# Two mixers of a decoder trunk: their attention interleaved with the input and output projections, other PSUM banks, other loops of evacuation

### What does this kernel compute?

```python
hn = rms_norm(x, attn_norm_g[l])
(q, kc, vc, ks, vs, kw, vw, gt, u, v, pin, bg, cg, hin) = jnp.split(hn @ w_in[l], offs, axis=-1)   # 1024 x 2188
ya = nsa_mixer(q, kc, vc, ks, vs, kw, vw, sigmoid(gt), ...)     # 3 branches of attention, 4 heads of 64
#      o = g0 * softmax(q kc') vc  +  g1 * softmax(q ks') vs  +  g2 * softmax(q kw') vw
#      kc, vc: blocks of 32 tokens -> matmul 2048x128 -> gelu -> matmul 128x64; q, kc, ks, kw normed and rotated
yb = u * (tril(sgu_w) @ rms_norm(v) + sgu_b)                    # SGU, 128 x 128 per head
yc = ((windowed mean of pin) - pin) @ pool_w * pool_scale       # windows 2, 4, 8, 16
yd = bg * causal_conv3(cg * hin, conv_w)
y  = concat(rms_norm(ya), rms_norm(yb), rms_norm(yc), rms_norm(yd))
x  = x + y @ w_out[l]                                           # 1024 x 1024
x  = x + FFN(rms_norm(x))                                       # dense SwiGLU, or experts
```

### What does the change do?

The work is the same but for `keep_warm`, which is gone from both mixers. Every engine's stream is put into a new order. The bands (`dlt_psum`) and the compression matmuls (`hid_psum`) go behind unit 6 of the input projection, the transposes of q and k behind unit 7, on other banks and with `zs` and `gq` as new places for the convolution's operands and for q and the bands' result. The output projection goes to banks 0 to 3, and each of its four units is cut in two parts of 12 matmuls that stand between the steps of the attention; the last two parts (chunks 0 and 1, those of the attention itself) and the transposes of the new x close the stage. ScalarE and VectorE make the parts of y (`split_hi`, `split_lo`) in four, two and two chunks.

```diff
-OUT_HALF = (1, 0, 0, 1)
+OUT = ((0, 1), (1, 1), (0, 0), (1, 0))
+PROB_BANKS = ((4,), (4, 7), (4,), (4, 5))
+SCORE_BANKS = ((2,), (6, 7), (5,), (6, 7))
+ATTN_OUT = ((2, 0), (2, 256), (5, 0), (6, 0))
...
@@ ScalarE, mixer(L): input projection, then attention
-                for c in range(5):
-                    for n in (2 * c + 3, 2 * c + 4): round_unit(act, units[n], in_words(n))
...
+                for c in range(3):
+                    round_unit(act, units[2 * c + 3], in_words(2 * c + 3))
+                    evacuate(c)
...
+                    round_unit(act, units[2 * c + 4], in_words(2 * c + 4))
+                for j in range(2):
+                    act.wait_ge(dlt_psum, 2 * L + j + 1)
+                    nc.scalar.copy(dlt[:, j], bank[6 + j][0:HD, :].rearrange("p (g s) -> p g s", g=2)).then_inc(dlt_ready, 1)
+                round_unit(act, wout[0])
+                evacuate(3)
+                round_unit(act, wout[1])
...
+                evacuate(4)
+                round_unit(act, wout[2])
...
                 k = 3 * L + 1
+                probs(0)
+                for m, done in ((2, 1), (1, 5), (3, 6)):
+                    act.wait_ge(mix_done, 6 * L + done)
+                    for t in range(NT):
+                        square_y(t, m)
+                split_hi(k, k, Y_ORDER[0:4])
+                probs(1)
...
                 copy_probs(0)
-                for i in (1, 2):
-                    probs(i)
-                    copy_probs(i)
+                split_hi(k, k, Y_ORDER[4:6])
...
+                round_unit(act, wout[3])
+                copy_probs(1)
+                probs(2)
+                copy_probs(2)
                 probs(3)
                 copy_probs(3)
-                split_hi(k, k, Y_ORDER[0:6])
...
                 split_hi(k, k, Y_ORDER[6:8])
-                round_unit(act, wout[3])
...
@@ VectorE, mixer(L): behind the input projection
+                normalise(1, 3, 6 * L + 1)
+                scores(1)
+                split_lo(k, k, Y_ORDER[0:4])
...
+                normalise(3, 4, 6 * L + 3)
...
+                split_lo(k, k, Y_ORDER[4:6])
...
                 attend(0)
-                attend(1, normalise_others)
+                rest_unit(dve, wout[3])
+                scores(2)
+                attend(1)
+                scores(3)
                 attend(2)
-                split_lo(k, k, Y_ORDER[0:6])
                 attend(3)
...
@@ TensorE, mixer(L): behind the input projection
+                def out_part(n, chunks, first=False, last=False, ends=False):
...
+                    for c in chunks:
+                        pe.wait_ge(xTl_ready, turned(k, c))
+                        j = c - 4 * h
+                        for t in range(NT):
+                            mm = three_passes(bank[2 * b + t][:, :], xTh[:, c, t * P:(t + 1) * P], xTl[:, c, t * P:(t + 1) * P],
+                                              wh[:, j, :], wl[:, j, :], first and c == chunks[0], last and c == chunks[-1])
...
+                scores(1)
+                turn_y(k, Y_ORDER[0:4], 6 * L + 2)
...
+                pe.wait_ge(xTl_ready, turned(k, Y_ORDER[3]))
+                out_part(0, (4, 5), first=True)
... (compression scores)
+                turn_probs(0)
+                out_part(2, (2, 3))
+                attend(0)
+                turn_y(k, Y_ORDER[4:6], 6 * L + 4)
... (transposed compression probabilities)
+                out_part(0, (6, 7), ends=True)
... (compression output)
-                attend(0, lambda: scores(2))
-                attend(1, lambda: scores(3))
...
-                attend(2, lambda: keep_warm(3, 1))
-                keep_warm(4, 1)
-                attend(3, turn_others)
-                for n in product(WOUT[L], W_OUT_UNITS, k, lambda n, t: bank[4 + 2 * (n // 2) + t], lambda n: FB,
-                                 lambda n: OUT_HALF[n]):
-                    if n == 0:
-                        turn_y(k, Y_ORDER[6:8], 4 * L + 4)
-                    if n == 2:
-                        turn_x(3 * L + 2, 0)
+                turn_probs(1)
+                pe.wait_ge(co_done, 2 * L + 2)
+                scores(2)
+                pe.wait_ge(a_done, 4 * L + 1)
+                attend(1)
+                scores(3)
+                pe.wait_ge(a_done, 4 * L + 2)
+                out_part(1, (4, 5), first=True)
+                turn_probs(2)
+                attend(2)
+                out_part(3, (2, 3))
+                pe.wait_ge(a_done, 4 * L + 3)
+                turn_probs(3)
+                attend(3)
+                out_part(1, (6, 7), ends=True)
+                turn_y(k, Y_ORDER[6:8], 6 * L + 6)
+                out_part(2, (0, 1), last=True, ends=True)
+                out_part(3, (0, 1), last=True, ends=True)
+                turn_x(3 * L + 2, 0)
```

More of the change, by code:

```diff
@@ L363, in xT_bank @@
         def xT_bank(k, c):
-            return bank[(3, 0, 1, 2)[c // 2] if is_y(k) else 2 + c // 2][:, (c % 2) * S:(c % 2 + 1) * S]
+            first = ((2, 3, 4, 5), (7, 1, 0, 3), (4, 5, 6, 7))[k % 3][c // 2]
+            return bank[first][:, (c % 2) * S:(c % 2 + 1) * S]
         def turned(k, c):
@@ L612, in mixer, with evacuate @@
                 act.wait_ge(x_rstd, 2 * L + 1)
-                for c in range(5):
-                    for n in (2 * c + 3, 2 * c + 4):
-                        if n < W_IN_UNITS:
-                            round_unit(act, units[n], in_words(n))
+                wout = [Unit(WOUT[L] + n) for n in range(W_OUT_UNITS)]
+                def evacuate(c):
                     act.wait_ge(used, WIN[L] + min(2 * c + 2, W_IN_UNITS))
@@ L643, in mixer @@
                                    bank[[6, 7, 5][j]][0:HD, :].rearrange("p (h s) -> p h s", h=2)).then_inc(qkT_ready, 1)
-                for j in range(2):
-                    act.wait_ge(dlt_psum, 2 * L + j + 1)
-                    nc.scalar.copy(dlt[:, j], bank[j][0:HD, :].rearrange("p (g s) -> p g s", g=2)).then_inc(dlt_ready, 1)
+                act.wait_ge(gelu_in, L + 1)
+                nc.scalar.activation(hz[:], hy[:], ACT.Exp, scale=-2.0 * GELU_C).then_inc(gelu_e, 1)
+                evacuate(4)
+                round_unit(act, wout[2])
                 def probs(i):
@@ L665, in square_y @@
                                          accum_out=ssy[:, t, m:m + 1]).then_inc(y_sq, 1)
[L667 to L671, removed]
+                    squares[0] += 1
+                    act.wait_ge(y_sq, 8 * L + squares[0])
                 def copy_probs(i):
@@ L865, in mixer, with rest @@
                     rest_unit(dve, units[2])
-                for n in range(SPL, W_IN_UNITS):
+                wout = [Unit(WOUT[L] + n) for n in range(W_OUT_UNITS)]
+                def rest(n):
                     rest_unit(dve, units[n], in_words(n))
[L868 to L875, removed]
                 def scores(i):
@@ L903, in mixer @@
                 V.tensor_reduce(ss[:, :, 0:6], tmp[:], AX_X, ALU.add).then_inc(qk_ss, 1)
-                dve.wait_ge(s_lay[L], LAY_LOADED)
-                link(V.tensor_scalar(g6[:, 0:NH, :], g6[:, 0:NH, :], HD ** -0.5, None, ALU.mult))
+                rest(6)
+                dve.wait_ge(sguT_psum, L + 1)
+                tt(sgT[:], bank[4][:, :].rearrange("p (g t) -> p g t", g=NH), bc(C("triu"), 1, NH),
+                   ALU.mult).then_inc(sguT_ready, 1)
                 dve.wait_ge(kdT_psum, L + 1)
@@ L912, in mixer @@
                     for hi in range(2):
-                        src = bank[4][half, :].rearrange("p (j n a two) -> p j n a two", j=2, n=16, two=2)[:, :, hi:hi + NCMP, :, s]
+                        src = bank[5][half, :].rearrange("p (j n a two) -> p j n a two", j=2, n=16, two=2)[:, :, hi:hi + NCMP, :, s]
                         dst = kvb[half, :, 8 * hi:8 * hi + 8, 0:NCMP].rearrange("p j a n -> p j n a")
@@ L922, in mixer @@
                 settle(a, b, c)
+                dve.wait_ge(s_lay[L], LAY_LOADED)
+                if L == 0:
+                    dve.wait_ge(s_tables, 16)
+                link(V.tensor_scalar(g6[:, 0:NH, :], g6[:, 0:NH, :], HD ** -0.5, None, ALU.mult))
                 qf = qk[:].rearrange("p t h d -> p t (h d)")
@@ L928, in mixer @@
                     i.then_inc(qk_ready, 1)
+                rest(8)
+                dve.wait_ge(v_rstd, 2 * (L + 1))
                 for t in range(NT):
@@ L959, in mixer @@
                 rest_unit(dve, wout[1])
+                dve.wait_ge(pr_ready, 10 * (L + 1))
+                z = pr[:, :, CG:CG + GW]
+                link(tt(z, z, pr[:, :, HIN:HIN + GW], ALU.mult))
+                settle(*[tt(zk[j], z, bc(cw[:, j, :], 1, NT), ALU.mult) for j in range(2)])
+                tt(zk[2], z, bc(cw[:, 2, :], 1, NT), ALU.mult).then_inc(z_ready, 1)
+                scores(0)
+                dve.wait_ge(poolY_psum, L + 1)
+                tt(xn[:, :, 2 * GW:3 * GW], bank[0][:, :].rearrange("p (t d) -> p t d", t=NT), bc(psc[:, :], 1, NT),
+                   ALU.mult).then_inc(mix_done, 1)
```

(123 more changed lines are left out.)

197 lines of the change are left out of this document (57 added, 140 removed).

### Where does the old version spend its time?

How to read it: one execution, slowest core, us unless ns; L and a number is a source line. 1 busy time by engine, 2 the same in 40 slices (tenths; PEclk the granted TensorE clock), 3 DMA queues, 4 the chain that set the end, 5 groups by cost and what they waited for, 6 DMA issues and landing times.

```text
span 1489.4 us, 19263 instructions
## 1 busy us (share of the span) xinstructions
PE 1468.1 (99%) x6898; PEld 1220.0 (82%) x6898; DVE 1144.0 (77%) x940; ACT 946.4 (64%) x832; POOL 56.1 (4%) x79
## 2 busy tenths in 40 slices
PE   7999999999999999999999999999999999999998
PEld 5888888888888878888888888888888888888886
DVE  4565455555566688888888889888888888888887
ACT  5435443443534477777777777777777777777774
POOL 2002000000010000000000000000000000000000
PEclk9969999999996999999999999999999999999999
DMA  9726565555530379999999999999999999999994
GB/s 357 218 84 174 187 199 182 196 190 177 176 123 29 127 278 377 375 372 390 381 318 389 378 360 397 366 342 387 380 371 363 392 376 323 392 370 352 411 399 160
DMA packets 194875, 440.06 MB, mean 295 GB/s; under 512 B 7208, under 2 KB 9504, under 8 KB 194704
## 3 DMA queue, kind: packets, MB, share of 16 engines
q1 hardware_dynamic: 191088, 426.40, 78.5%
q0 software_dynamic: 3744, 13.08, 3.7%
HBM read 433.16 MB, written 6.29 MB: 295 GB/s over the span
## 4 chain that ended last, share of the span: by engine, by line
PE 94%; DMA 3%; DVE 2%; ACT 1%; issue 0%; SPq 0%; DVEq 0%
PE bank L387 28%; PE bank L389 28%; PE bank L388 28%; DMA raw<-in_w_in 3%; PE bank L1550 2%; PE bank L1435 1%; DVE wlo L354 1%; PE bank L1503 1%; PE bank L1378 1%; PE bank L1446 1%; PE bank L1669 0%; PE bank L1668 0%; ACT whi L349 0%; PE bank L1341 0%; PE bank L1312 0%
## 5 line engine op out<-in xcount | busy, mean ns | idle before, releaser
L354 DVE TENSOR_TENSOR wlo<-raw,whi 128x2048 fp32r<-128x2048 f32 (+1 forms) x404 | 922.1, 2286 | 217.9 <-ACT whi L349 217.6
L349 ACT ACTIVATE whi<-raw 128x2048 fp32r<-128x2048 f32 (+1 forms) x404 | 773.2, 1915 | 397.9 <-PE bank L389 386.2
L387 PE MATMUL bank<-whi,xTh 128*128 128x512 f32 (+1 forms) x1360 | 534.6, 393 | 6.6 <-issue 4.0
L389 PE MATMUL bank<-whi,xTl 128*128 128x512 f32 (+1 forms) x1360 | 527.3, 388 | 0.0
L388 PE MATMUL bank<-wlo,xTh 128*128 128x512 f32 (+1 forms) x1360 | 526.4, 387 | 0.0
L387 PEld LDWEIGHTS bank<-whi,xTh 128*128 128x128 f32 x1360 | 255.9, 188 | 60.0 <-issue 4.7
L389 PEld LDWEIGHTS bank<-whi,xTl 128*128 128x128 f32 x1360 | 255.7, 188 | 53.6
L388 PEld LDWEIGHTS bank<-wlo,xTh 128*128 128x128 f32 x1360 | 256.1, 188 | 49.9
L387 PE MATMUL bank<-whi,gTh 128*128 128x512 f32 x544 | 212.6, 391 | 0.0
L389 PE MATMUL bank<-whi,gTl 128*128 128x512 f32 x544 | 211.8, 389 | 0.0
L388 PE MATMUL bank<-wlo,gTh 128*128 128x512 f32 x544 | 211.7, 389 | 0.0
(11 more groups left out here) (225 smaller groups left out, 628.5 us busy)
## 6 DMA issues: line engine op xcount, KB each, us to landing
raw<-in_expert_w SPq DMA_DIRECT2D x336, 1024.0 KB, 6.8
raw<-in_ffn_w SPq DMA_DIRECT2D x42, 1024.0 KB, 5.0
raw<-in_w_in SPq DMA_DIRECT2D x16, 1024.0 KB, 5.6
raw<-in_w_out SPq DMA_DIRECT2D x8, 1024.0 KB, 8.7
big<-in_cmp_w POOLq DMA_DIRECT2D x4, 1024.0 KB, 8.9
ct<-in_consts SPq DMA_DIRECT2D x1, 1373.0 KB, 14.9
raw<-in_w_in SPq DMA_DIRECT2D x2, 560.0 KB, 17.6
x<-in_x SPq DMA_DIRECT2D x1, 1024.0 KB, 5.1
```

What stands on the lines that cost most here:

```text
L349: nc.scalar.activation(u.hi[:, 0:n], u.raw[:, 0:n], ACT.Copy).then_inc(s_hi, 1)
L354: nc.vector.tensor_tensor(u.lo[:, 0:n], u.raw[:, 0:n], u.hi[:, 0:n].bitcast(F32), ALU.subtract).then_inc(s_lo, 1)
L387: nc.tensor.matmul(o, xh, wh, start=start, stop=False)
L389: return nc.tensor.matmul(o, xl, wh, start=False, stop=stop)
```

### What were the times without the change?

| | |
|---|---|
| median of 3 runs | 1480.33 us (1478.09 to 1490.85) |
| the profiled execution, its own time | 1491.32 us |
| its span in the trace | 1489.4 us |
| mean granted TensorE clock of it | 0.979 |
| TensorE busy | 1468.1 us (99%) |
| VectorE busy | 1144.0 us (77%) |
| ScalarE busy | 946.4 us (64%) |
| chain that ended last | TensorE 94%, DMA 3%, VectorE 2%, ScalarE 1% |

### Faster or slower?

Run time went up by 1.8%.

| | before | after |
|---|---|---|
| median | 1485.59 us (4 runs, 1478.09 to 1492.45) | 1512.66 us (4 runs, 1512.28 to 1513.11) |
| ratio, 95% interval | | 1.0183 [1.0122, 1.0245] |
| span of the profiled execution | 1489.4 us | 1510.5 us |
| mean granted TensorE clock of it | 0.979 | 0.985 |

The change makes the kernel slower by 1.8%. One thing about the kernel before must be known to read this: its executions lie at two levels, with few between them. In 18 executions of one later series ten took 1477 to 1483 us with a mean granted clock of 0.987 to 0.990, six 1491 to 1493 us with 0.978 to 0.981, and two fell between.

A forecast was written before the change was run, and what follows sets the result against it. The prediction took TensorE to bound both mixers, at a low clock in their attention. Clock gain 25 us plus removed zeros 4 us minus new waits 16 us saved about 13 us, giving 1468 us, between 1455 and 1482 us.

The forecast's parts named there:

- the gain by the clock: Attention of both mixers: holding TensorE at 2.4 GHz shrinks the 51 us at 0.51 by about 25 us.
- the new waits: Both mixers: TensorE has little to do at four places, by estimate 8 us per mixer, 16 us in all.
- Step 1: Attention of both mixers: TensorE bounds it with almost no wait, at clock 0.51 for 27 and 24 us.
- Step 2: Attention of both mixers: at 2.4 GHz the 51 us at clock 0.51 shrink by about 25 us.
- Step 3: Attention of both mixers: output projection parts, 24 us of wide matmuls in the second mixer, stand between steps to hold 2.4 GHz.
- Step 4: Both mixers: waits at first turned y chunks, first output part, last normalisation and new x's transposes, 16 us in all.
- The way to the other side: Waits keep 0.51 through half of each output projection: 12 us per mixer lost, about 1500 us; slower by over 1%: 0.08.

### Why was the prediction wrong?

The kernel went from 1485.6 to 1512.7 us (ratio 1.0183 [1.0122, 1.0245]) where 1468 us, in a range of 1455 to 1482 us, was forecast.

**The main cause** is new waits of TensorE for VectorE and ScalarE, with almost no clock gained to pay for them. Against a trace of the kernel before at 1479.4 us, the trace of the kernel after is 32.9 us longer. TensorE's waits grew from 15.0 to 43.5 us, 28.5 us of it. The time at the low clock, from the mean clocks of 0.988 and 0.985, grew by some 10 us, which at the 0.47 us per us worked out below is about 5 us. The removed matmuls on zeros go the other way with 4.0 us. That leaves some 3 to 4 us whose cause stays open. By stage, with the 13.6 us of matmuls that moved from the tail (what follows the last attention step) into the attention set right, each attention stretch became about 7.5 us longer and the tails, up to the last transposes of the new x, 7.3 and 7.7 us. The other 3 us lie ahead of the first attention (1.2 us) and between the first tail and the second attention (1.9 us).

**The steps that failed** are the gain by the clock, forecast at 25 us, of which 8 us came against the execution on the page and none against the better one, and the new waits, forecast at 16 us, which came to 27 us and more. One by one:

**Step 1, TensorE bounds the mixers at a low clock, 51 us of it.** Right for the execution on the page, and wrong as a base for the median. The 51 us at a granted clock of 0.51 were those of an execution of 1491 us. Ten of 18 later executions of the kernel took 1477 to 1483 us, and in a trace of such a one each mixer has only 10.6 us at the low level. The changed kernel has 9.7 us. The page's own time beside the median, 1491.3 against 1480.3 us, was on the table and was not asked about.

**Step 2, full clock gives back 25 us of 51 us.** The price of a low microsecond was nearly right, the number of them was not. The two traces of the kernel before differ by 16.5 us at the low level in the first attention, and by 7.7 us in its length (40.5 against 32.8 us), so the low clock costs 0.47 of its length; in the second attention it is 6.5 us for 13.4 us. The Trainium skill, page TensorE: Matmul & The Clock Gate, section Terms, puts the penalty at about the throttled time times (1 - K/N), half at the low level. By that rule the 16.5 us would cost an estimated 8.3 us; the trace agrees nearly, with 7.7 us. What was missing is low time to win back. In the better execution 10.6 us per mixer were left, an estimated 5 us at this price. With wide matmuls on zeros added between the steps of the kernel before, one mixer ran at 1.00 throughout and its attention took 28.9 us without the zeros, 3.9 us less than the 32.8 us. Over the whole span the changed kernel has, from its mean clock, some 45 us at the low level, against 63 us in the execution on the page and 35 us in the better one: an estimated 8 us won against the first and 5 us lost against the second, where 25 us were forecast.

**Step 3, parts of the output projection between the attention's steps hold the clock.** Borne out only within the changed order. With that order and no part inserted, an attention has 30 us at the low level; with five parts it has 9.7 us. But the order alone moves it too: with no part inserted and the preparation of y put back as well, the first attention has 19 us (44 us at 0.78), and the old order has 10.6 us in one execution and 27.1 us in another without any part.

**Step 4, new waits of about 8 us per mixer, 16 us in all.** Mis-sized: they came to 27 us against the page, 28.5 us against the better execution. Four places were named: ahead of the first transposed chunks of y, ahead of the first output part, at the last normalisation, and at the transposes of the new x. In the kernel after they hold 0.94, 2.91, 1.60 and 4.7 us in the first mixer, and some 20 us in both. Another 7.4 us lie at places not named: ahead of the third output part (1.39 us per mixer) and at the attention's own steps, which wait for VectorE and ScalarE (2.3 us per mixer). The early preparation of y is not all of it. With all parts put back behind the attention, the kernel took 1511.5 us, with 8.3 us of waits per mixer; with the preparation of y put back as well, it took 1499.8 us, but 7.1 us of waits were left in the first attention, and most of the 11.7 us came with a mean clock that rose from 0.975 to 0.985. In the tail the wait was not for the split of y alone. The addition to x stood behind the rest of a weight unit, that behind its rounding, that behind the squares. Moving the addition ahead on VectorE alone gave 1504.8 us, 7.9 us less than the change: that wait of 4.05 us went, but waits as a whole fell by only 2.2 us, and the mean clock rose from 0.985 to 0.989.

**Not foreseen at all: the input side.** Moving the compression matmuls and the bands into the input projection was taken as neutral. On its own, with everything behind it as before, it took 1498.5 us, 1.0087 [1.0053, 1.0121], because these 10 us had hidden the evacuation and the products ahead of the convolution, which then waited 2.92 us in each mixer, and because the clock stayed low for as long as in the slower executions of the kernel before in all ten of its own (mean clocks of 0.977 to 0.982). In the full change other matmuls cover this wait, so these figures do not add up to the whole.

**The way to the other side** was named as waits that leave the clock low through half of the output projection, with 1500 us. The kernel did end slower, by 13 us more than that, with the attention and its inserted parts at 0.91: the waits themselves were the larger part.

What stays open is why the kernel before has the shorter low stretch in one execution and the longer in the next. With the same 17 added matmuls on zeros per mixer, one mixer kept the clock and the other lost it for 17 us. Whether the input side's lower clock comes from that wait alone was not tried. Nor was a kernel with the old order of the attention's own steps and the parts inserted, which would tell what that order costs in the full change.

### What carries over to other kernels?

Compare the profiled execution with the median before building on its page: here they were 11 us apart, and the difference was the very term the change was to win. An order in which TensorE shows no waits, as here before, is worth something in itself: moving filler work away, or putting work of the next stage ahead in the streams of VectorE and ScalarE, can turn chains that were hidden into waits. When an edit is tried, read its waits and its clock apart: three edits here moved the time by 7.5 to 11.7 us while the waits as a whole moved by 1 to 3 us. Before moving matmuls, ask what stands hidden behind them, and in each engine's stream what the moved work now stands ahead of.

### What did the runs show of the hardware?

The same program on the same inputs kept the high clock for very different lengths. In the first mixer the low level lasted 27.1 us in one execution (40.5 us of attention) and 10.6 us in another (32.8 us). The Trainium skill, page TensorE: Matmul & The Clock Gate, section Part 1: The HAM clock gate, says of the start of a kernel that the count of slow matmuls varies from run to run. These two traces show such a variation in mid-kernel, at a price of 12 us in 1480.

A GpSimd power of a 32x1 tile took 0.54 us in the kernel before, with small VectorE operations around it. It took 2.57 us, in the kernel after too, where a VectorE operation with two SBUF inputs of 128x2048 began just ahead of it; it ended 0.4 us behind that one. From the timelines, the kernel before and then the one with all parts behind:

```profile
80.09 0.54 POOL L504 TENSOR_TENSOR rsc<-ssc,ct 32x1 f32<-32x1 f32 x1
```

```profile
85.26 2.27 DVE L361 TENSOR_TENSOR wlo<-raw,whi 128x2048 fp32r<-128x2048 f32 x1
...
85.35 2.57 POOL L512 TENSOR_TENSOR rsc<-ssc,ct 32x1 f32<-32x1 f32 x1
```

The Trainium skill, page GPSIMD Engine Reference, section 1. Specifications, names this contention for VectorE instructions with two SBUF inputs; the trace agrees, with 2.0 us lost ahead of the statistics of y, which stand behind that power on GpSimd.
